# The order of the first loads: tokens behind one modulation piece, convolution weights ahead of the fourth

### What does this kernel compute?

```python
def rmsnorm(x, g):
    return x * lax.rsqrt(jnp.mean(x * x, axis=-1, keepdims=True) + EPS) * g

c_act = jax.nn.silu(c)
mod = c_act @ ada_w[i] + ada_b[i]                 # 1024 x 6144 weight
sh1, sc1, g1, sh2, sc2, g2 = jnp.split(mod, 6, axis=-1)
h = rmsnorm(x, norm_mix_g[i]) * (1 + sc1) + sh1
y = conformer_conv(h, conv_w_in[j], ...)          # h @ w_in first
...
```

### What does the change do?

The eight token loads are issued behind the first piece of the modulation weight instead of behind the second. The loads of the first convolution weights are issued ahead of the fourth piece's wait, behind the third piece, instead of behind the tokens. No transfer is added or taken away, and what the other engines do and wait for is unchanged.

```diff
             for n, j in enumerate(FIRST_PIECES):
+                if n == 3:
+                    load_conv_weights(k, sp, 0)
                 if n >= slots:
                     sp.wait_ge(ada_used, n - slots + 1)
                 sp.dma_start(ring[:, n % slots], modulation_source(k, j)).then_inc(ada_in[n % slots], 16)
-                if n == 1:
+                if n == 0:
                     for t in range(TT):
                         sp.dma_start(k.x_tok[:, t, :], x[:, t, :]).then_inc(x_in[t], 16)
-                    load_conv_weights(k, sp, 0)
             load_conv_weights(k, sp, 1)
```

### Where does the old version spend its time?

The page is one execution under the profiler, slowest core; times in us unless marked ns, Lnnn a source line. Parts: engine busy times, 40 slices in busy tenths (PEclk is TensorE's granted clock), DMA queues, the critical chain, the costliest instruction groups (busy, mean ns, idle before and its releaser), DMA issues. The chain is left out here.

```text
span 2632.4 us, 49136 instructions
## 1 busy us (share of the span) xinstructions
PE 2408.7 (92%) x19345; PEld 1252.9 (48%) x19345; DVE 1591.8 (60%) x2637; ACT 1128.6 (43%) x1815; POOL 790.8 (30%) x915
## 2 busy tenths in 40 slices
PE   4999896899899996779999989799999999999999
PEld 3555544455455553345444434344444444444544
DVE  6787776222222223476499999735756747747853
ACT  6110454232223333555556558514634724715720
POOL 2012021333333333332355522101611702603502
PEclk8999897999999998889899999899999999999999
DMA  8686658699999998310112239632002011020133
GB/s 251 183 271 227 226 169 341 241 408 408 409 409 381 406 407 313 97 64 17 39 42 80 96 98 198 189 123 107 9 2 104 9 50 55 9 89 25 65 120 128
DMA packets 213450, 451.71 MB, mean 172 GB/s; under 512 B 112656, under 2 KB 122256, under 8 KB 204816
## 3 DMA queue, kind: packets, MB, share of 16 engines
q1 hardware_dynamic: 171360, 368.02, 39.3%
q0 software_dynamic: 23344, 43.67, 5.2%
q10 hardware_dynamic: 18560, 37.39, 4.1%
HBM read 371.07 MB, written 58.94 MB: 163 GB/s over the span
## 5 line engine op out<-in xcount | busy, mean ns | idle before, releaser
L2860 POOL TENSOR_TENSOR group_words<-group_words 128x1024 f16<-128x1024 f16 x64 | 153.0, 2413 | 377.4 <-PE i_pj L146 368.2
L1587 PE MATMUL m_gu<-arena,m_xT 128*32 128x256 f32 x2880 | 234.1, 390 | 6.4 <-DMA arena<-in_moe_w_up 6.4
L1667 DVE TENSOR_TENSOR m_xT<-m_xm,row_gain 128x256 f32<-128x256 f32 x89 | 38.0, 427 | 306.3 <-PE m_gu L1587 306.3
L144 PE MATMUL i_pj<-hT,group_words 128*128 128x512 f16 x384 | 146.3, 381 | 13.4 <-ACT group_words L354 7.7
L1587 PEld LDWEIGHTS m_gu<-arena,m_xT 128*32 128x32 f32 x2880 | 118.3, 112 | 66.9 <-issue 18.0
L1642 ACT ACTIVATE m_sg<-m_gu 64x256 f32<-64x256 f32 x88 | 33.6, 382 | 265.1 <-PE m_gu L1587 265.1
L144 PE MATMUL s_pj<-hT,arena 128*128 128x512 f16 x368 | 141.1, 383 | 5.8 <-issue 5.8
L146 PE MATMUL i_pj<-hT,group_words 128*128 128x512 f16 x384 | 146.3, 381 | 0.0
L145 PE MATMUL i_pj<-hT,group_words 128*128 128x512 f16 x384 | 146.3, 381 | 0.0
L145 PE MATMUL s_pj<-hT,arena 128*128 128x512 f16 x368 | 141.1, 383 | 0.0
L146 PE MATMUL s_pj<-hT,arena 128*128 128x512 f16 x368 | 140.9, 383 | 0.0
(11 more groups left out here) (642 smaller groups left out, 6632.9 us busy)
## 6 DMA issues: line engine op xcount, KB each, us to landing
arena<-in_moe_w_down SPq DMA_DIRECT2D x17, 2048.0 KB, 24.9
arena<-in_moe_w_up SPq DMA_DIRECT2D x16, 2048.0 KB, 22.3
arena<-in_moe_w_gate SPq DMA_DIRECT2D x16, 2048.0 KB, 24.5
x_tok<-in_ada_w ACTq DMA_DIRECT2D x8, 2048.0 KB, 12.3
conv_y<-in_moe_w_gate SPq DMA_DIRECT2D x7, 2048.0 KB, 28.4
conv_y<-in_moe_w_up SPq DMA_DIRECT2D x7, 2048.0 KB, 15.5
hT<-in_moe_w_gate SPq DMA_DIRECT2D x6, 2048.0 KB, 26.1
hT<-in_moe_w_up SPq DMA_DIRECT2D x6, 2048.0 KB, 22.1
```

What stands on the lines that cost most here:

```text
L144: nc.tensor.matmul(out, lhsT=lh, rhs=rh, start=start, stop=False)
L1587: last = nc.tensor.matmul(gu_ps[tile(j), 0:FFN // 2], lhsT=xT[:, c % 2, c // 2, :], rhs=expert_unit(k, e, part)[:, c, halves[i]], start=c ...
L1667: nc.vector.tensor_tensor(xT[:, :, :, :], xm[:, :, :, :], of_rows(shift), ALU.add).then_inc(xt_sb, 1)
L2860: return tuple(k.nc.gpsimd.tensor_tensor(k.y_U[:, t % 2, n], k.adt_parts[:, n, t, heads].unsqueeze(2).to_broadcast([P, HPG, P]), k.upto16. ...
```

### How long did it take before?

| | before |
|---|---|
| median of 3 runs | 2631.97 us (2629.19 to 2634.11) |
| the profiled execution: its own time | 2634.09 us |
| the profiled execution: span | 2632.4 us |
| PE busy in the span | 2408.7 us (92%) |
| DVE, ACT, POOL busy | 60%, 43%, 30% |
| HBM read | 371.07 MB |

### What did the forecast say?

VectorE, working in program order, was taken to end the first stage: normalising 6.6 us later, tiles 5.0 us later if GpSimd holds them up, the rest 5 to 6.6 us later, taken as 5.5: 2637.5 us, range 2634 to 2641.

### What happened to the run time?

About level: a run takes 0.25% more time than it did.

The changed kernel took 2639.19 us (median of 20 runs, 2632.36 to 2643.42), the kernel before 2632.51 us (20 runs, 2627.73 to 2634.94). The ratio is 1.0025 (1.0018 to 1.0032): slower by about 6.6 us, with 4.7 to 8.4 us as the interval. The profiled execution of the changed kernel took 2636.94 us, with a span of 2635.2 us.

A forecast was written before the change was run, and what follows sets the result against it.

The forecast's parts named there:

- The second piece lands near 25.9 us, and VectorE idles 9.4 us: First stage, load queue: 4.19 MB of tokens precede the second modulation-weight piece, landing it near 25.9 us; VectorE idles some 9.4 us.
- The rival: Load queue serves second piece together with tokens, near 16 to 20 us, hidden behind squares; about 2632 us; within 0.2%: 0.45.
- The products take 6.7 us: First stage, VectorE: its products with the second piece take 6.7 us and end near 32.6 us.
- Sums, scale and statistics add 2.9 us, and normalising starts near 35.5, 6.6 us later: First stage, behind the products: TensorE's sums, scale and statistics add about 2.9 us; normalising starts near 35.5 instead of 28.93.
- VectorE's three tiles take 6.92 us beside GpSimd and end near 40.9: First stage, token tiles: if GpSimd's pass, ending near 39.0, holds them up, they end near 40.9 instead of 35.85, 5.0 us later.
- After that nothing changes: First stage, behind the tiles: no further shift; the third piece is there, and the fourth is used long after it lands.
- The rest starts later by the same 5 to 6.6 us: Everything after the first stage: TensorE is busy 92% of the span, so it starts 5 to 6.6 us later; 5.5 taken.

### Why the kernel became slower, and where the prediction was right and wrong

The main cause: the second piece of the modulation weight came into use 9.9 us later (at 26.29 instead of 16.42), because 4.19 MB of tokens went ahead of it on the same queue, and VectorE idled 9.49 us for it. The tokens' statistics stand behind that piece in VectorE's program, so the tokens' earlier arrival was worth much less: it spared VectorE two waits for ScalarE, 1.75 and 1.35 us before. The first stage ended 5.63 us later. Everything after it started later by about as much; the time rose by 6.6 us (4.7 to 8.4). That the late piece is enough was shown with GpSimd's pass over the convolution weights moved to ScalarE, so that GpSimd ran nothing beside VectorE there: the new order still made normalising start 6.0 us later than the old one (2639.97 against 2632.53 us).

- *The second piece lands near 25.9 us, and VectorE idles 9.4 us.* Right: its use began at 26.29, after 9.49 us of idle time. From the first piece's use at 10.70 that is (4.19 + 2.10) MB in 15.6 us, 403 GB/s. The rival, in which the queue serves the piece together with the tokens and brings it by 16 to 20 us, did not occur. The Trainium skill, "DMA: Bandwidth & Descriptors", in the section "Two DMAs through the same engine are not ordered", says that descriptors of one queue start in order on each DMA engine; the landing agrees with that.
- *The products take 6.7 us.* A little long: 6.0 us, as GpSimd had finished the taps by then, beside which these products ran in the kernel before. They ended at 32.3 instead of 32.6.
- *Sums, scale and statistics add 2.9 us, and normalising starts near 35.5, 6.6 us later.* Wrong: it started at 40.20, 11.3 us later. GpSimd's pass began at 34.28, ahead of the gain and the variance. These took 3.50 and 1.82 us instead of 0.17 each. With the pass moved behind VectorE's three token tiles, they took 0.17 and 0.16 us, and normalising started at 35.26, so the 2.9 us themselves were right.
- *VectorE's three tiles take 6.92 us beside GpSimd and end near 40.9.* The term was placed wrongly: the hold fell on the gain and the variance, and the tiles, behind GpSimd's end at 39.66, took 2.08 us. They ended at about 42.3, 6.4 us later than before, where 5.0 had been forecast. The step that failed is thus which operations of VectorE meet GpSimd's pass. The sum forgave it, since the hold cost about as much in either place, 5.0 us on the gain and the variance and 4.8 us on the tiles before (6.92 us against 2.08). That was luck: with the tokens moved alone, the same pass met the products and cost them 3.3 us.
- *After that nothing changes.* Nearly: the lower half and the last two pieces followed without a wait, but TensorE's last sums were 0.8 us faster (VectorE waited 1.15 us for them instead of 1.96), so that 6.4 us became 5.6. That the stage's shift came out beside the forecast 5.5 is in part luck: one step was 1.4 us too small, and 0.8 us came back that were not forecast.
- *The rest starts later by the same 5 to 6.6 us.* Right as far as it can be measured: the first expert operation came 5.3 us later, and the median is 6.7 us higher. Where the stage's last sum came 3.0 us later (the weights moved alone), the ratio of the times was 1.0011; with 4.1 us (the tokens moved alone) it was 1.0020, with 5.6 us (both) 1.0025. Two variants of the changed kernel with 6.4 us came to 1.0027 (GpSimd's pass behind the tiles) and 1.0023 (the pass on ScalarE). The intervals, about 0.001 to either side, overlap, so single pairs do not show the order.

The two parts of the change don't add up. The tokens moved alone delayed the stage's last sum by 4.1 us, the weights moved alone by 3.0 us, both by 5.6 us (each less by the 0.8 us of TensorE's faster sums): the later weights alone leave VectorE idle for 8.44 us until GpSimd's pass is done, and behind the late second piece that idle time is gone. What was forecast, 2637.5 us, is 1.7 us under the measured 2639.19; the shift of the stage, 5.6 us, was forecast as 5.5. Whether the rest of the 6.6 us is anything but scatter stays open; its interval includes 5.6.

### What carries over to other kernels?

Data that arrives earlier helps only if the engine that must act on it is free to: here tokens that came 5.1 us earlier saved VectorE waits of 1.75 and 1.35 us, and the piece behind them made it idle for 9.49 us. Read the program order of every consumer, and look for the operation behind which the use stands, before moving a load ahead of another on a shared queue. On a queue that is already at its rate, a transfer moved ahead delays what it passes by about its bytes over that rate, as here 4.19 MB at 403 GB/s did; so put first what the engine that ends the stage needs first. And where a long GpSimd operation shares the time with VectorE, ask which operation of VectorE it will meet after the move: a 0.17 us operation took 3.50 us here.

### What did the runs show of the hardware that was not expected?

GpSimd's one pass (128x2048, 5.4 to 5.5 us) held up an operation of VectorE beside it, whatever the size of that operation: a token tile before (5.60 us for one, where three take 2.08 alone), one of the products with the tokens moved alone (4.01 us instead of 0.75), and in the changed kernel a gain of 128x8 (3.50 instead of 0.17) and then the variance (1.82 instead of 0.16). The tile in the kernel before, and the products with the tokens moved alone (least, median and longest ns):

```profile
28.93 5.60 DVE L321 TENSOR_SCALAR hT<-x_tok,mix_ss 128x1024 f32<-128x1024 f32 x1
```

```profile
L197 DVE SCALAR_TENSOR_TENSOR mod_parts<-ada_ring,csilu,mod_parts x28: 750/752/4010, 11.5 to 54.0; 128x512 f32<-128x512 f32 x28
```

The Trainium skill, "SBUF — State Buffer", in the section "SBUF: two separate sides", says that a VectorE operation in a two-port mode, or one with two inputs in SBUF against a GpSimd operation that reads SBUF, shares a pair of ports with GpSimd, that whichever starts first has the pair for the whole instruction, and that the other blocks fully. The operations with one input agree: the variance ended at 39.69 and the pass at 39.66, and the tile, 0.74 us long by itself, ended 0.55 us after the pass. Those with two inputs do not: the gain ended at about 37.9, 1.7 us before the pass, and the held product at 33.4, 1.2 us before it, and the product behind it took its usual 0.75 us while the pass still ran. Reckoned as the end of the held operation less its usual length, an estimate from these rows, the two-input operations were let go some 3.5 us after the pass began, in both kernels, and the one-input operations some 5.2 us after. The profile's spans on GpSimd are rough, and only two operations of each kind were met.

TensorE's granted clock took other turns with the shift, and with it the last sums. Stretches of 4 us, first of the kernel before and then of the changed kernel (stretch, length, PE busy with count, granted clock, DMA share, GB/s):

```profile
41.00:45.00 4.00, 0.99 (x5) 0.84 0.03 10
45.00:49.00 4.00, 4.00 (x21) 0.50 0.02 4
49.00:53.00 4.00, 2.26 (x10) 0.50 0.00 0
```

```profile
49.00:53.00 4.00, 4.00 (x35) 1.00 0.00 0
53.00:57.00 4.00, 2.57 (x24) 1.00 0.00 0
57.00:60.00 3.00, 0.63 (x6) 1.00 0.30 61
60.00:64.00 4.00, 4.00 (x12) 0.57 0.43 61
```

Before, TensorE was busy for 0.99 us of the 4 us before 45, its clock fell to the lower level (0.50, 1.2 GHz), and the last eight sums were made at that level, in 1.86 us. After, its transpositions kept it busy until 54.9, and the last sums, from 56.36, were made at 2.4 GHz, in 1.05 us; the clock fell behind them, when TensorE had been busy for 0.63 us of 3. In the five other traces the last sums took 1.05 us in the four where the granted clock was 1.00 and 1.86 us in the one where it was 0.50 (the new order with the pass on ScalarE). The clock is not the only thing that sets their length: the first eight, at 16.64 in the kernel before, took 1.84 us in a stretch with 1.00.
